# Delta heads: the 32x32 diagonal blocks turned by VectorE instead of TensorE

### Which function is being tuned?

```python
def gated_delta_scan(q, k, v, g, beta):
    ...
    decay = masked_exp_tril(g_cs)
    strict = jnp.tril(jnp.ones((cq, cq), bool), -1)
    k_beta = kc * bc[..., None]
    v_beta = vc * bc[..., None]
    lower = jnp.where(strict, jnp.einsum('nbhid,nbhjd->nbhij', k_beta, kc) * decay, 0.0)
    eye = jnp.eye(cq, dtype=lower.dtype)
    t_inv = lax.linalg.triangular_solve(lower + eye, jnp.broadcast_to(eye, lower.shape), left_side=True, lower=True, unit_diagonal=True)
    u = t_inv @ v_beta
    w = t_inv @ (k_beta * jnp.exp(g_cs)[..., None])
    ...
```

### What was edited?

The turn of the diagonal blocks of units 0 to 7 was eight TensorE transposes into PSUM, copied out block by block by ScalarE. Now VectorE writes them with four block transposes from SBUF to SBUF (`diagonal_turned`), at the end of step i = 2 of a stage, and in the input projection behind its fifth set of slots. The turn of `x` was eleven TensorE transposes and three ScalarE copies. It is now four VectorE block transposes (`turned`) in slot 7, into a `xt` that is cleared once.

```diff
 def prepare_products(pe, delta, h, b0):
...
-    def rows(g):
-        if g == 0:
-            pe.wait_ge(delta.s_km, h * 3 + 3)
-        else:
-            pe.wait_ge(delta.s_exp, NQ * h + 2)
-        pe.wait_ge(delta.s_nt, NQ * h + g + 1)
-        for k in range(4):
-            last = pe.transpose(delta.ps[:, b0 + row_bank(h, g), k * P:(k + 1) * P], delta.nt[rn_][:, 4 * g + k, :], delta.ident[:, :])
-        last.then_inc(delta.s_pnf, 1)
...
-    def diagonal_out(g):
-
-        if g == 0 and h > 0:
+    def diagonal_out():
+
+        if h > 0:
             act.wait_ge(delta.s_lo, h * 16)
-        if g < 2:
-            act.wait_ge(delta.s_pnf, h * 2 + g + 1)
-            src, units = delta.ps[:, b0 + row_bank(h, g), :].rearrange("p (t i) -> p t i", t=4), slice(4 * g, 4 * g + 4)
-        else:
-            act.wait_ge(delta.s_nt, NQ * h + NQ)
-            src, units = delta.nt[h % NTS][:, NT:, :], slice(NT, U)
+        act.wait_ge(delta.s_nt, NQ * h + NQ)
         for b in range(NB):
             q = slice(b * B, (b + 1) * B)
-            last = act.activation(delta.diagonal[q, units, :], src[q, :, q], ACT.Copy)
+            last = act.activation(delta.diagonal[q, NT:, :], delta.nt[h % NTS][q, NT:, q], ACT.Copy)
         last.then_inc(delta.s_nf, 1)
...
+def diagonal_turned(dve, delta, h):
+
+    if h > 0:
+        dve.wait_ge(delta.s_lo, h * 16)
+    dve.wait_ge(delta.s_nt, NQ * h + 2)
+    for b in range(NB):
+        q = slice(b * B, (b + 1) * B)
+        last = dve.transpose(delta.diagonal[q, 0:NT, :], delta.nt[h % NTS][q, 0:NT, q])
+    last.then_inc(delta.s_nd, 1)
...
-                    def turned(q):
-                        d, u0, u1 = QUADS[q]
-                        b = bank(TURNED + q)
-                        pe.wait_ge(s_x, h * NB + NB)
-                        for k in range(u1 - u0):
-                            last = pe.transpose(ps[:, b, k * P:(k + 1) * P], x[:, u0 + k, :], ident[:, :])
-                        last.then_inc(s_pxt, 1)
...
-                    turned_out, y5_out = out(xt, s_pxt, s_xt, TURNED), out(y5, s_py5, s_y5, M5T)
+                    y5_out = out(y5, s_py5, s_y5, M5T)
...
-                            (7, turned_out, 0), (8, turned_out, 1), (9, turned_out, 2),
...
+                    def turned():
+
+                        dve.wait_ge(s_x, h * NB + NB)
+                        for b in range(NB):
+                            q = slice(b * B, (b + 1) * B)
+                            last = dve.transpose(xt[q, :, q], x[q, :, q])
+                        last.then_inc(s_xt, 1)
...
-                    return [(2, off_diagonal), (14, u5, 0), (15, u5, 1), (16, u5, 2), (18, t5, 0), (19, t5, 1)]
+                    return [(2, off_diagonal), (7, turned), (14, u5, 0), (15, u5, 1), (16, u5, 2), (18, t5, 0), (19, t5, 1)]
...
                         slots(fin, SL * i + 3, SL * i + 5, hf)
+                        if i == 2 and hp is not None:
+                            diagonal_turned(dve, delta, hp)
```

More of the change, by code:

```diff
@@ L224, in __init__ @@
         self.s_qk = self.sem("qk_done")
-        self.s_pnf = self.sem("pnf")
+        self.s_nd = self.sem("diagonal_turned")
         self.s_nf = self.sem("diagonal_done")
@@ L242, in column @@
     return mem[name][:, t, c:c + 1]
-def row_bank(h, g):
-    return 2 if g == 0 else (NQ * h + 1) % 2
 def query_quads(Q):
@@ L268, in prepare_products @@
 def prepare_products(pe, delta, h, b0):
-    r, rn_ = h % KEEP if h is not None else 0, h % NTS if h is not None else 0
+    r = h % KEEP if h is not None else 0
     def turned(g):
@@ L274, in turned @@
         if g == 0 and h > 0:
-            pe.wait_ge(delta.s_nf, 3 * h)
+            pe.wait_ge(delta.s_km, 3 * h)
             pe.wait_ge(delta.s_exp, NQ * h)
@@ L302, in between @@
                   ).then_inc(delta.s_seg, 1)
-    def rows(g):
-        if g == 0:
-            pe.wait_ge(delta.s_km, h * 3 + 3)
-        else:
-            pe.wait_ge(delta.s_exp, NQ * h + 2)
-        pe.wait_ge(delta.s_nt, NQ * h + g + 1)
-        for k in range(4):
-            last = pe.transpose(delta.ps[:, b0 + row_bank(h, g), k * P:(k + 1) * P], delta.nt[rn_][:, 4 * g + k, :], delta.ident[:, :])
-        last.then_inc(delta.s_pnf, 1)
     return [(0, turned, 0), (1, turned, 1), (2, turned, 2), (4, gram, 0), (5, gram, 1), (6, gram, 2),
-            (9, between, 0), (10, between, 1), (13, between, 2), (13, rows, 0), (15, rows, 1)]
+            (9, between, 0), (10, between, 1), (13, between, 2)]
 def prepare_functions(act, delta, h, b0):
@@ L364, in store_blocks @@
             act.wait_ge(delta.s_li, h * 32)
-        act.wait_ge(delta.s_nf, 3 * h + 3)
+        act.wait_ge(delta.s_nf, h + 1)
+        act.wait_ge(delta.s_nd, h + 1)
         act.dma_start(delta.low_d[:, :, :, :].rearrange("x b r k -> (b r) x k"), delta.diagonal).then_inc(delta.s_lo, 16)
@@ L376, in prepare_functions @@
             (5, masks, 1), (10, exps, 0), (11, exps, 1), (11, masks, 2),
-            (14, exps, 2), (14, diagonal_out, 0), (15, diagonal_out, 1), (16, diagonal_out, 2),
-            (17, store_blocks), (20, load_blocks)]
+            (14, exps, 2), (16, diagonal_out), (17, store_blocks), (20, load_blocks)]
 def unit_length(dve, delta, h):
@@ L614, in phase_front @@
         BEGIN_AT = (4, 10)
-        PE_SLOTS = {0: (0, 4), 1: (4, 8), 3: (8, 12), 4: (12, 14), 5: (14, 16)}
+        PE_SLOTS = {0: (0, 4), 1: (4, 8), 3: (8, 12), 4: (12, 14)}
         ACT_SLOTS = {0: (0, 4), 1: (4, 8), 3: (8, 12), 4: (12, 15), 5: (15, 18), 6: (18, 24)}
@@ L1519, in _ @@
                                     slots(masked_grams[h], *DVE_SLOTS[o], h)
+                                if o == 4:
+                                    diagonal_turned(dve, delta, h)
                         if t.name == "z":
@@ L1576, in phase_gdn @@
         s_x = sem("x_done")
-        s_pxt = sem("pxt")
         s_xt = sem("xt_done")
@@ L1619, in col @@
             return column(mem, name, t, c)
-        TURNED, M5T, U5, T5, Y6, U6, USES = 0, NQ, 2 * NQ, 3 * NQ, 3 * NQ + 2, 3 * NQ + 4, 3 * NQ + 6
+        M5T, U5, T5, Y6, U6, USES = 0, NQ, 2 * NQ, 2 * NQ + 2, 2 * NQ + 4, 2 * NQ + 6
         def use_bank(h, use):
@@ L1627, in read @@
         def read(h, use):
-            for first, sem_, n in ((U6, s_u6, 2), (Y6, s_y6, 2), (T5, s_t5, 2), (U5, s_u5, NQ), (M5T, s_y5, NQ), (0, s_xt, NQ)):
+            for first, sem_, n in ((U6, s_u6, 2), (Y6, s_y6, 2), (T5, s_t5, 2), (U5, s_u5, NQ), (M5T, s_y5, NQ)):
                 if use >= first:
@@ L1676, in _ @@
                 pool.memset(mask5[:, :], 0.0)
-                pool.memset(x[:, :, :], 0.0).then_inc(s_pre, 1)
+                pool.memset(x[:, :, :], 0.0)
+                pool.memset(xt[:, :, :], 0.0).then_inc(s_pre, 1)
                 pool.wait_ge(s_pre, 1)
@@ L1716, in m5t @@
                         pe.wait_ge(s_m5, h + 1)
-                        pe.wait_ge(s_xt, h * NQ + q + 1)
+                        pe.wait_ge(s_xt, h + 1)
                         for k in range(u1 - u0):
@@ L1760, in u6 @@
                         last.then_inc(s_pu6, 1)
-                    return [(6, turned, 0), (7, turned, 1), (8, turned, 2), (10, m5t, 0), (11, m5t, 1), (12, m5t, 2),
+                    return [(10, m5t, 0), (11, m5t, 1), (12, m5t, 2),
                             (13, u5, 0), (14, u5, 1), (15, u5, 2), (17, t5, 0), (18, t5, 1),
```

### What did one profiled run look like?

One profiled execution on the slowest core, in us unless ns is written; L12 is line 12 of the kernel. 1 busy time (PEld: TensorE's weight loads), 2 busy tenths in 40 slices (PEclk: granted clock), 3 DMA queues, 4 the chain that ended last, 5 costly groups with the idle time before them and its releaser, 6 DMA issues. The chain is left out here.

```text
span 1576.0 us, 21040 instructions; the slowest of 8 cores (1562.5 to 1576.0 us)
## 1 busy us (share of the span) xinstructions
PE 1371.4 (87%) x7851; PEld 1190.6 (76%) x7851; DVE 786.9 (50%) x1611; ACT 637.6 (40%) x1232; POOL 595.5 (38%) x702
## 2 busy tenths in 40 slices
PE   7899798988979987788878778869999997987996
PEld 7899798988969977577767656768989986763443
DVE  3685779789788644366764344242221215151001
ACT  5454335656443575555553214223333332141000
POOL 0002416444432037877786006645555553000000
PEclk9988789999989998799998768979999998898998
DMA  7234243142511633322222105333333330862860
GB/s 238 96 96 129 70 131 111 50 148 73 155 54 55 179 104 107 67 56 56 56 39 38 22 1 202 135 119 130 118 127 133 124 117 0 278 230 107 296 237 13
DMA packets 124970, 177.11 MB, mean 112 GB/s; under 512 B 49974, under 2 KB 107990, under 8 KB 113734
## 3 DMA queue, kind: packets, MB, share of 16 engines
q1 hardware_dynamic: 78918, 153.44, 30.7%
q10 hardware_dynamic: 45952, 22.34, 4.9%
HBM read 154.35 MB, written 21.41 MB: 112 GB/s over the span
## 5 line engine op out<-in xcount | busy, mean ns | idle before, releaser
L1461 DVE SCALAR_TENSOR_TENSOR begun<-begun 128x128 f32<-128x128 f32 (+1 forms) x664 | 275.2, 482 | 1.7 <-ACT begun L1174 0.9
L111 PE MATMUL ps<-in_xh,in_wh 128*128 128x330 f32 (+3 forms) x752 | 257.9, 345 | 9.9 <-DVE in_wl L1298 9.9
L112 PE MATMUL ps<-in_xl,in_wh 128*128 128x330 f32 (+3 forms) x752 | 249.1, 333 | 0.0
L113 PE MATMUL ps<-in_xh,in_wl 128*128 128x330 f32 (+3 forms) x752 | 249.0, 333 | 0.0
L111 PEld LDWEIGHTS ps<-in_xh,in_wh 128*128 128x128 f32 (+2 forms) x752 | 148.9, 198 | 10.9 <-DVE in_wl L1298 9.9
L2268 POOL TENSOR_TENSOR l_wl<-raw,l_wh 128x2048 fp32r<-128x2048 f32 x26 | 120.4, 4631 | 95.2 <-ACT l_wh L2416 95.2
L112 PEld LDWEIGHTS ps<-in_xl,in_wh 128*128 128x128 f32 (+2 forms) x752 | 148.9, 198 | 0.9 <-issue 0.2
L113 PEld LDWEIGHTS ps<-in_xh,in_wl 128*128 128x128 f32 (+2 forms) x752 | 148.4, 197 | 0.3
L2522 DVE TENSOR_TENSOR xown<-xown_t 128x384 f32<-128x384 f32 x32 | 46.6, 1455 | 195.3 <-ACT xown_t L2444 194.9
L435 POOL TENSOR_TENSOR begun<-begun,gd_tmp 88x126 f32<-88x126 f32 (+22 forms) x217 | 97.5, 449 | 17.0
L1307 DVE TENSOR_TENSOR in_wl<-raw,in_wh 128x2048 fp32r<-128x2048 f32 (+1 forms) x26 | 62.0, 2386 | 67.6 <-ACT in_wh L1105 67.6
(11 more groups left out here) (378 smaller groups left out, 3088.2 us busy)
## 6 DMA issues: line engine op xcount, KB each, us to landing
l_w<-arg_w SPq DMA_DIRECT2D x16, 2048.0 KB, 8.2
raw<-arg_w_in SPq DMA_DIRECT2D x25, 1024.0 KB, 7.5
raw<-arg_w SPq DMA_DIRECT2D x21, 1024.0 KB, 5.0
scr<-begun ACTq DMA_DIRECT2D x52, 256.0 KB, 2.3
l_raw<-arg_w SPq DMA_DIRECT2D x11, 1024.0 KB, 5.1
xt<-rows SPq DMA_DIRECT2D x8, 768.0 KB, 9.9
raw<-arg_w_out SPq DMA_DIRECT2D x6, 1024.0 KB, 8.4
xt<-scr SPq DMA_DIRECT2D x11, 512.0 KB, 5.2
```

What stands on the lines that cost most here:

```text
L111: pe.matmul(out, wh, xh, start=first, stop=False)
L112: pe.matmul(out, wh, xl, start=False, stop=False)
L113: return pe.matmul(out, wl, xh, start=False, stop=last)
L1461: ins = dve.scalar_tensor_tensor(out=out, in0=src, scalar=weight(v, j), in1=out, op0=ALU.mult, op1=ALU.add)
```

### What were the times without the change?

| | before |
|---|---|
| median of 3 runs | 1576.23 us (1575.35 to 1583.84) |
| the profiled execution | 1577.75 us |
| span of its slowest core | 1576.0 us |
| busy: PE, DVE, ACT, POOL | 87%, 50%, 40%, 38% |
| start of the first and the last substitution of the trace | 576.8 us, 833.8 us |

### Did it help?

Slower: a run takes 1.0% more time than it did.

| | before | changed |
|---|---|---|
| median | 1578.51 us (6 runs) | 1597.32 us (6 runs) |
| ratio of the changed kernel | | 1.0101, 95% interval 1.0055 to 1.0147 |
| the profiled execution | 1577.75 us | 1597.68 us |
| span of its slowest core | 1576.0 us | 1596.0 us |
| busy DVE, ACT on that core | 786.9, 637.6 us | 818.1, 608.6 us |

A forecast was written before the change was run, and what follows sets the result against it. The path was taken as engines working in a fixed order: blocks placed, turned, updates, decays, store, load, substitution. Terms -5 + 7 - 2 - 1 gave about -1, so 1577 us, no change; range 1563 to 1591 us.

The forecast's parts named there:

- The price of a transpose: On VectorE, at plain-row cost: four transposes of 352 columns take 2.1 us, four of 256 take 1.7 us.
- The feared half rate: Strongest way to slower: 4-byte transposes at half rate add some 3 us to each of six stages, ending at 1593 us.
- The stages without the scan: Two stages without window scan: update follows placing by 2.1 us instead of 4.0, store some 2.5 us earlier; minus 5 in all.
- The stages with the scan: Four stages with window scan, VectorE busy with masks: about plus 2.5 us, 1.8 each after partial absorption, plus 7 in all.
- 2.1 for x's turn: In each window-scan stage, four VectorE transposes of 352 columns add 2.1 us to VectorE's line.
- The triangle's net of 0.6: In window-scan stages: 1.7 us holding up the next residuals and last decay, against 1.1 back from ScalarE's missing copy.
- The copy's 1.1: In each window-scan stage, ScalarE's missing copy gives back 1.1 us.
- The absorption: In window-scan stages, part of about plus 2.5 us vanishes where placing waits for the inverses, leaving 1.8 each.
- What was taken away: Nineteen TensorE turns a head, five ScalarE evictions, eight small copies; credits include 1.1 us for a later ScalarE copy.
- The ends: Stages after the last substitution give back 2 us; the input projection, where TensorE loses sixteen turns, gives back 1.
- The 1 us of the input projection: In the input projection, TensorE loses sixteen turns, which gives back 1 us.

### Why was the prediction right or wrong?

The main cause: in the four stages in which preparation and window scan run together, VectorE's fixed order is what the other engines wait for, and both turns were put ahead of work that they wait for. The length of the delta heads' part, from VectorE's first masking of the off-diagonal parts to the copy that begins the last outside scan, shows it. It was 282.0 us before and 302.4 in the changed kernel. The kernel before with only VectorE's eight transposes of a head added, read by nobody, has 305.2. With the transposes cut to one unit of 32 columns each, the other units keeping an earlier head's blocks, it was 283.0.

**The price of a transpose: right.** It was put at 2.1 us for four of 352 columns and 1.7 us for four of 256, from plain VectorE rows. Measured: 2.17 and 1.78 us. The feared half rate did not come; that the time forecast for it, 1593 us, came out near the measured one is chance.

**The stages without the scan: wrong, though the part on x held.** There are two, and they were said to gain 5 us together. The update of the running state followed the placing (ScalarE's copies of the inverted blocks into x) by 2.2 us, where it was 4.0, as forecast. But the terms named, 1.9 us from this and 1.1 from a ScalarE copy less 1.7 for the triangle's turn, give 1.3 a stage and 2.6 in all, not 5. VectorE's idle time of 7.58 us, too, had begun ahead of the placing and not behind it. Over the two stages x's turn alone gave 67.8 us against 69.5, but the triangle's alone made them 71.5, and both together 72.0: 2.5 us lost. With the triangle's turn moved half a step earlier they took 67.5.

**The stages with the scan: right in sign, wrong in size, and this is the step that failed.** They were put at 2.5 us each, cut to 1.8 as the placing's wait for the inverses would absorb some, 7 in all. They cost 4.9 each, 19.5 in all, 12.5 more than forecast. The terms were 2.1 for x's turn, 1.7 for the triangle's, less 1.1 for a ScalarE copy.

- x's turn was sized rightly: by itself it cost 2.2 us a stage.
- The triangle's net of 0.6 was not: by itself it cost 3.0. It did bring the second of the stage's four updates 1.1 us earlier, and the steps behind it then grew by 4.4 us, 2.6 more than its own 1.78.
- The copy's 1.1 did not reach the end of the stage. With all of TensorE's and ScalarE's work kept and the turns added, the four stages took 165.6 us, and 164.8 without that work.
- Missing was a term for TensorE's clock. In the changed kernel TensorE, kept waiting by VectorE, worked 1.12 us of a stretch of 3.44 and ran the next 2.45 us at a granted clock of 0.50; eight products took 2.05 us instead of 1.06. Behind the triangle's turn it ran 2.98 us at 0.50. Where the turns were only added, TensorE's busy time for the same instructions rose by 2.7 us a stage, which bounds what the clock can have cost there.
- The absorption bought nothing that shows. On the slowest core before, the placing had waited 1.19 and 2.22 us for the inverses in two of the four stages, and in the changed kernel nowhere; the stages grew by 4.9 us even with that slack used up.

**What was taken away: worth next to nothing in the sum.** TensorE loses nineteen turns a head, and ScalarE three large copies and eight small ones; the forecast counted five large and eight small, the two groups of small ones twice. This was credited with single microseconds. With turns of 0.8 us the kernel stands at 0.9993 of before, interval 0.9956 to 1.0029, and the comparison with the turns only added gives 0.2 us a stage. One reason shows in the clock. Between the first and second update, behind the turn of x, it fell from 1.00 to 0.82; with TensorE's turns put back idle it was 0.92, with all its work kept 1.00, and with VectorE's turns cut short 0.99. So there it took both to bring the clock down, the wait for VectorE and the missing turns. Behind the triangle's turn it fell with TensorE's turns and without them, and put back idle they left the whole part at 301.7 us and the clock of the four stages at 0.83.

**The ends.** The stage behind the last preparation fell from 32.2 to 29.6 us and the last took 1.5 us more, so 1.1 gained for a forecast 2. The 1 us of the input projection can't be told: its end varies by several microseconds from core to core and run to run.

Open is how much of the 4.9 us is clock alone. No run held the clock up through a whole stage while VectorE's line stayed long. The two turns' own lengths are 3.95 us of it. That leaves 1 us for the clock, or 2 where the copy's 1.1 is taken off first: an estimate from the figures above.

### What carries over to other kernels?

Where every engine runs a fixed program, price a move by where the new instruction stands, and not by what it costs or frees: the same 1.78 us on VectorE cost 3.0 us a stage just behind a subtraction and next to nothing half a step earlier, where VectorE idled behind another engine. Before you move work off TensorE, look for the idle time in brackets ahead of the receiving engine's next rows; if there is none, its length is added, and if TensorE then waits, its clock may halve for the microseconds behind, as it did here. To test such a theory, add the new work to the old kernel with nobody reading it: this measures the longer line by itself, and the difference to the full change is what the removed work was worth.

### What did the runs show of the hardware?

VectorE's 32x32 block transpose of 4-byte elements from and to strided blocks in SBUF runs at the plain rate: 201, 434 and 534 ns for 32, 256 and 352 columns on 32 partitions, about 1.04 ns a column. TensorE's granted clock fell from 1.00 to 0.50 inside busy stages: once after it had worked 1.12 us of 3.44, once after 2.17 of 4.74, and it stood there for the 2.45 and the 2.98 us behind. At 0.50 eight products of 128x128 took 2.05 us, at 1.00 they took 1.06. Nineteen idle transposes a head, put back in the old slots, lifted the mean clock behind the first wait from 0.82 to 0.92, did not lift it behind the second (0.85 against 0.90), and won no time.
